# Keys and values exchange a ring slot, ScalarE makes the query copies, the first sampled sequence is peeled

**Trace summary.** The page is one execution under the profiler, slowest core; times in us unless marked ns, Lnnn a source line. Parts: engine busy times, 40 slices in busy tenths (PEclk is TensorE's granted clock), DMA queues, the critical chain, the costliest instruction groups (busy, mean ns, idle before and its releaser), DMA issues.

```text
span 1857.8 us, 27829 instructions
## 1 busy us (share of the span) xinstructions
PE 1717.1 (92%) x10995; PEld 1083.4 (58%) x10995; DVE 526.8 (28%) x1164; ACT 242.6 (13%) x619; POOL 153.7 (8%) x274
## 2 busy tenths in 40 slices
PE   7899999999999999996888999999689989999997
PEld 4466666666667786764666777777533333333334
DVE  3110000000018754456555121111313223332233
ACT  2010000000001200211222200000221111111113
POOL 1001111111112000240000000000010000000000
PEclk9899999999999999997999999999799999999999
DMA  9999877776624433646999795333599999999981
GB/s 338 398 382 343 301 261 295 283 274 250 247 92 152 155 104 116 229 180 225 354 392 391 293 355 206 95 148 124 211 410 426 428 428 428 428 428 427 428 359 51
DMA packets 157868, 531.13 MB, mean 286 GB/s; under 512 B 19909, under 2 KB 64107, under 8 KB 136187
## 3 DMA queue, kind: packets, MB, share of 16 engines
q1 hardware_dynamic: 128834, 432.24, 60.2%
q0 software_dynamic: 18176, 97.15, 14.0%
q10 hardware_dynamic: 10786, 0.75, 0.5%
HBM read 510.95 MB, written 19.15 MB: 285 GB/s over the span
## 4 chain that ended last, share of the span: by engine, by line
PE 66%; DMA 12%; issue 12%; SPq 3%; DVE 3%; POOL 1%; DVEq 1%; POOLq 1%; ACT 1%; ACTq 0%
PE ps L712 63%; DMA ring<-in_w_up_e_dram 6%; PE ps L722 3%; DMA xT<-in_w_ada_dram 2%; DMA xT<-in_w_in_dram 2%; DMA ring<-in_w_ada_dram 1%; SPq L437 1%; SPq L431 1%; POOL work L592 1%; POOLq L591 1%; DVE ring L1954 0%; DVE work L1571 0%; DVEq L2260 0%; DVE work L1580 0%; DMA ring<-in_cache_k_dram 0%
## 5 line engine op out<-in xcount | busy, mean ns | idle before, releaser
L712 PE MATMUL ps<-hT,ring 128*128 128x288 f32 x2304 | 586.9, 411 | 4.8 <-PE ps L712 3.3
L712 PEld LDWEIGHTS ps<-hT,ring 128*128 128x128 f32 x2304 | 430.3, 190 | 168.4 <-issue 56.8
L712 PE MATMUL ps<-ring,work 128*64 128x512 f32 (+1 forms) x1408 | 335.5, 626 | 14.6 <-DVE work L1580 6.6
L712 PE MATMUL ps<-z,ring 128*128 128x288 f32 (+1 forms) x1040 | 257.2, 409 | 4.5 <-PE ps L712 2.7
L712 PEld LDWEIGHTS ps<-z,ring 128*128 128x128 f32 x1040 | 197.5, 191 | 63.4 <-issue 6.6
L1580 DVE COPY z<-ps 128x288 f32<-128x288 f32 (+5 forms) x70 | 47.6, 686 | 535.2 <-PE ps L712 526.4
L712 PEld LDWEIGHTS ps<-ring,work 128*64 128x64 f32 (+1 forms) x1408 | 97.1, 136 | 174.0 <-issue 160.8
L1577 DVE SCALAR_TENSOR_TENSOR xT<-ps,modT,xT 128x256 f32<-128x256 f32 x144 | 63.7, 479 | 183.4 <-PE ps L712 183.3
L1363 ACT ACTIVATE z<-ps 128x512 f32<-128x512 f32 (+3 forms) x79 | 44.0, 607 | 517.0 <-PE ps L712 513.1
L1363 ACT ACTIVATE work<-ps 128x288 f32<-128x288 f32 (+2 forms) x57 | 27.7, 486 | 601.9 <-PE ps L712 601.9
L712 PE MATMUL ps<-work,z 128*128 128x288 f32 (+3 forms) x418 | 87.3, 372 | 10.8 <-DVEq L2203 7.3
(11 more groups left out here) (236 smaller groups left out, 1001.3 us busy)
## 6 DMA issues: line engine op xcount, KB each, us to landing
ring<-in_w_in_dram SPq DMA_DIRECT2D x36, 2048.0 KB, 14.2
ring<-in_w_down_e_dram SPq DMA_DIRECT2D x32, 2048.0 KB, 18.1
ring<-in_w_up_e_dram SPq DMA_DIRECT2D x24, 2048.0 KB, 19.4
ring<-in_w_ada_dram SPq DMA_DIRECT2D x16, 2048.0 KB, 16.9
z<-in_w_ada_dram POOLq DMA_DIRECT2D x32, 1024.0 KB, 7.8
xT<-in_w_ada_dram POOLq DMA_DIRECT2D x32, 1024.0 KB, 7.0
ring<-in_cache_v_dram SPq DMA_DIRECT2D x64, 512.0 KB, 5.8
ring<-in_cache_k_dram SPq DMA_DIRECT2D x64, 512.0 KB, 5.9
```

Source lines behind the costliest of these rows:

```text
L712: return nc.tensor.matmul(o, lhsT, rhs, start=start, stop=stop, skip_group_check=free)
```

**Timings so far.**

| | before |
|---|---|
| median of 3 runs | 1856.55 us (1850.34 to 1860.96) |
| profiled execution, own time | 1859.33 us |
| its span | 1857.8 us |
| PE busy | 1717.1 us, 92% |
| DVE busy | 526.8 us, 28% |
| ACT busy | 242.6 us, 13% |
| bytes moved | 531.13 MB, mean 286 GB/s |

**Task.**

```python
def fox_sample(q, k_new, v_new, logf_new, cache_k, cache_v, cache_logf, page_table):
    k_past = cache_k[page_table].reshape(DB, -1, H, Dh)      # 8 sequences, 8 pages of 128 rows, 8 heads of 128
    v_past = cache_v[page_table].reshape(DB, -1, H, Dh)
    ...
    s_past = jnp.einsum('bqhd,bkhd->bhqk', q, k_past).astype(jnp.float32) * scale
    s_past = s_past + Fn[..., None] + R[:, :, None, :]
    s_new = jnp.einsum('bqhd,bkhd->bhqk', q, k_new).astype(jnp.float32) * scale
    s_new = s_new + Fn[..., :, None] - Fn[..., None, :]
    s_new = jnp.where(jnp.tril(jnp.ones((T, T), dtype=bool))[None, None], s_new, -jnp.inf)
    p = jax.nn.softmax(jnp.concatenate([s_past, s_new], axis=-1), axis=-1).astype(v_new.dtype)
    return (jnp.einsum('bhqk,bkhd->bqhd', p[..., :P], v_past)
            + jnp.einsum('bhqk,bkhd->bqhd', p[..., P:], v_new))
```

**Patch.** The second half of the keys goes to slot 3 and the second half of the values to slot 1. VectorE no longer makes the sixteen query copies and the two copies into `r_turn`; ScalarE does, the former after heads 5 and 7 of prompt attention. The scores of the new tokens are issued by TensorE inside the last head of prompt attention, and VectorE takes them in and makes the first transpose there too. The first sequence stands before the loop, without a weighing, and its late gate tile stands ahead of the turning of its probabilities. The late gate's first weight is issued ahead of the second sequence's keys. The up weights 1 and 3 exchange slots too.

```diff
-            pages(0, 2, lead(2))
-            pages(0, 3, lead(3))
+            pages(0, 2)
+            pages(0, 3)
             store_gate(20)
             store_gate(21)
             pages(0, 0)
             store_gate(22)
             store_gate(23)
             pages(0, 1)
-            pages(1, 0)
-            pages(1, 1)
             sp.wait_ge(sem("r_turn_ready"), 1)
             late_gate_weights(0)
+            pages(1, 0)
+            pages(1, 3)
             with sp.Fori(0, DB - 2) as b:
                 pages(b + 2, 0)
-                pages(b + 2, 1)
+                pages(b + 2, 3)
                 late_gate_weights(b + 1)
                 pages(b + 1, 2)
-                pages(b + 1, 3)
+                pages(b + 1, 1)
@@ TensorE
                 if i >= 1:
+                    if i == H_B:
+                        for g in range(2):
+                            for c in range(4):
...
+                        last.then_inc(reach("s_new_ready"), 1)
                     h = i - 1
                     pe.wait_ge(sem("fox_prob"), h + 1)
...
             pe.wait_ge(sem("q4_ready"), 1)
-            for half in range(2):
-                pe.wait_ge(sem(f"kv_full{2 + half}"), 128)
-            with pe.Fori(0, DB) as b:
+            score(0)
+            late_gate(0)
+            turn_probs(0)
+            with pe.Fori(1, DB) as b:
                 score(b)
                 weigh_values(b - 1)
                 turn_probs(b)
@@ ScalarE
                 last.then_inc(sem("fox_exp"), 1)
+                if h in (5, 7):
+                    act.wait_ge(sem("kv_stored"), 6 * 16)
+                    for part in ((0, 1), (2, 3))[h // 7]:
+                        for a in range(4):
+                            last = f(q4[32 * a:32 * a + 32, :, part, :], qb[32 * part:32 * part + 32, :, TP:T], ACT.Copy)
+                if h == 7:
+                    last.then_inc(sem("q4_ready"), 1)
                 keep_gates(*((), (), (20,), (), (21,), (), (22,), (23,))[h])
+            act.wait_ge(*step("s_new_ready"))
+            for g in range(2):
+                act.wait_ge(sem(f"r_rep_full{g}"), 64)
+                last = f(r_turn[:, g, :].rearrange("p (a n i) -> p a n i", a=4, n=NPG), r_rep[:, g, :].rearrange("p (n a i) -> p a n i", n=NPG, a=4), ACT.Copy)
+            last.then_inc(sem("r_turn_ready"), 1)
@@ VectorE, last head of prompt attention
                     v.sem_inc(sem("fox_prob"), 1)
+                    if i == H_B:
+                        v.wait_ge(sem("oa_final"), 1)
+                        turn_keys(0, 0, 1, False)
                     v.wait_ge(sem("fox_turned"), h + 1)
...
                     copy(probT[:, h % 2, :], ps[:, 3, 0:3 * P]).then_inc(sem("fox_pt"), 1)
+                    if i == H_B:
+                        score_new()
...
+            turn_keys(0, 1, 4, False)
```

More of the change, by code:

```diff
@@ L304, in freed, with up_place @@
         def freed(n):
-            return place(n) + 1 + (EXTRA + lead(n % SLOTS) if n >= UP and n % SLOTS < 4 else 0)
-        def lead(s):
-            return 1 if s in (2, 3) else 0
+            return place(n) + 1 + (EXTRA if n >= UP and n % SLOTS < 4 else 0)
         def freed_for_pages(s):
-            return place(UP + s) + 1 + lead(s)
+            return place(UP + s) + 1
+        KEYS, VALUES = (0, 3), (2, 1)
+        def up_place(n):
+            return UP + {1: 3, 3: 1}.get(n, n)
         def filled(n):
@@ L426, in gates_back, with pages @@
                                  gates_kept[:, (part * KT + 4 * g) * T:(part * KT + 4 * g + 4) * T]).then_inc(sem(f"gates_back{g % 2}"), 16)
-            def pages(b, s, used_before=0):
-                name = ("cache_k", "cache_v")[s // 2]
+            def pages(b, s):
+                name, half = ("cache_k", KEYS.index(s)) if s in KEYS else ("cache_v", VALUES.index(s))
                 for n in range(4):
-                    pg = sp.value_load(ptab[0:1, ds(b * NPG + (s % 2 * 4 + n), 1)], min_val=0, max_val=io["cache_k"].shape[1] - 1)
+                    pg = sp.value_load(ptab[0:1, ds(b * NPG + (half * 4 + n), 1)], min_val=0, max_val=io["cache_k"].shape[1] - 1)
                     if n == 0:
@@ L435, in pages @@
                             sp.wait_ge(*step("gla_scratch_free"))
-                        sp.wait_ge(sem(f"ring_free{s}"), b + (freed_for_pages(s) - used_before))
+                        sp.wait_ge(sem(f"ring_free{s}"), b + freed_for_pages(s))
                     sp.dma_start(slot(s)[:, n * 1024:(n + 1) * 1024],
@@ L453, in _ @@
             pages(0, 1)
-            pages(1, 0)
-            pages(1, 1)
             sp.wait_ge(sem("r_turn_ready"), 1)
             late_gate_weights(0)
+            pages(1, 0)
+            pages(1, 3)
             with sp.Fori(0, DB - 2) as b:
                 pages(b + 2, 0)
-                pages(b + 2, 1)
+                pages(b + 2, 3)
                 late_gate_weights(b + 1)
                 pages(b + 1, 2)
-                pages(b + 1, 3)
+                pages(b + 1, 1)
             def up_weights(n):
-                sp.wait_ge(sem(f"ring_free{(UP + n) % SLOTS}"), freed(UP + n))
+                at = up_place(n)
+                sp.wait_ge(sem(f"ring_free{at % SLOTS}"), freed(at))
                 src = io[("w_up_a", "w_up_b")[n % 2]][0, :, n // 2 * 512:(n // 2 + 1) * 512]
-                sp.dma_start(slot(UP + n).rearrange("p (k n) -> p k n", k=8),
-                             src.rearrange("(k p) n -> p k n", p=P)).then_inc(sem(f"ring_full{(UP + n) % SLOTS}"), 16)
+                sp.dma_start(slot(at).rearrange("p (k n) -> p k n", k=8),
+                             src.rearrange("(k p) n -> p k n", p=P)).then_inc(sem(f"ring_full{at % SLOTS}"), 16)
             late_gate_weights(DB - 1)
@@ L473, in _ @@
             pages(DB - 1, 2)
-            pages(DB - 1, 3)
+            pages(DB - 1, 1)
             for i in range(3):
@@ L1046, in _ @@
                 if i >= 1:
+                    if i == H_B:
+                        for g in range(2):
+                            for c in range(4):
+                                h = 4 * g + c
+                                o = ps[32 * c:32 * c + 32, 0, g * TS:(g + 1) * TS]
+                                mm(o, qb[:, h, TP:T], kb[:, h, TP:T], True, False)
+                                last = mm(o, ident[0:H_B, h:h + 1].to_broadcast([H_B, TS]), fT[:, TP:T], False, True)
+                        last.then_inc(reach("s_new_ready"), 1)
                     h = i - 1
@@ L1069, in _ @@
             pe.wait_ge(sem("fox_out"), H_B)
[L1070 to L1076, removed]
             pe.wait_ge(*step("s_new_copied"))
@@ L1112, in weigh_values @@
                 for half in range(2):
-                    pe.wait_ge(sem(f"kv_full{2 + half}"), b * 64 + 128)
+                    pe.wait_ge(sem(f"kv_full{VALUES[half]}"), b * 64 + 64)
                     for g in range(2):
@@ L1117, in weigh_values @@
                                 h = 4 * g + c
-                                v = slot(2 + half)[:, (n % 4) * 1024 + h * P:(n % 4) * 1024 + (h + 1) * P]
+                                v = slot(VALUES[half])[:, (n % 4) * 1024 + h * P:(n % 4) * 1024 + (h + 1) * P]
                                 last = mm(ps[32 * c:32 * c + 32, 6 + g, 0:P], pTS[:, g, n, 32 * c:32 * c + 32], v, n == 0, False)
-                    last.then_inc(sem(f"ring_free{2 + half}"), 1)
+                    last.then_inc(sem(f"ring_free{VALUES[half]}"), 1)
                 for g in range(2):
@@ L1148, in up_tiles @@
                     g, kind, t = n // 8, n // 4 % 2, n % 4
-                    at = UP + 2 * g + kind
+                    at = up_place(2 * g + kind)
                     if t == 0:
@@ L1584, in _ @@
                             ("up_bank_free", 8), ("gate_up_read", 1),
-                            ("merged", 1), ("o_all_ready", 2), ("pt_copied", 5), ("kv_full2", 64), ("kv_full3", 64),
+                            ("merged", 1), ("o_all_ready", 2), ("pt_copied", 5), ("o_b_ready", 1),
                             *((f"ring_free{s}", 1) for s in range(SLOTS)), *((f"spare_free{n}", 1) for n in range(len(spare))),
@@ L1912, in _, with turn_keys, score_new @@
             v.sem_inc(reach("f_tok_copied"), 1)
+            def turn_keys(b, first=0, last=4, again=True):
+                for n in range(first, last):
+                    g, half = n // 2, n % 2
+                    if g == 0:
+                        v.wait_ge(sem(f"kv_full{KEYS[half]}"), b * 64 + 64)
+                    if again:
+                        v.wait_ge(sem("s_scored"), b * 2 + (g - 1))
+                    nc.vector.transpose(kT[:, g, 4 * half:4 * half + 4], slot(KEYS[half]).rearrange("p (n g e) -> p n g e", n=4, g=2)[:, :, g]).then_inc(sem("keys_turned"), 1)
+                    if g == 1:
+                        v.wait_ge(sem("keys_turned"), b * 4 + (n + 1))
+                        v.sem_inc(sem(f"ring_free{KEYS[half]}"), 1)
+            def score_new():
```

(15 more changed lines are left out.)

**Predicted.** TensorE's idle time at the head's hand-over, then transfers in the loop (392 GB/s, 24 us a turn), were taken as bounds. Of 18 us saved, 13 to 18 would reach the end: 1856.5 - 14.5 = 1842 us, range 1834 to 1851.

**Effect.** The edit hardly moved the run time (-0.3%).

The changed kernel took 1850.87 us (median of 20 runs, 1846.47 to 1860.63) against 1856.85 us for the kernel before (20 runs, 1850.34 to 1861.59): a ratio of 0.997, 95% interval 0.9959 to 0.9982. That is 6.0 us faster, or 0.3%, where 14.5 us were forecast. The profiled execution took 1849.86 us, and its span is 1848.4 us.

A forecast was written before the change was run, and what follows sets the result against it.

The forecast's parts named there:

- The first scores: Head, first sequence: scoring starts at about 844 us, 7.5 us earlier than 851.27, after three transposes from about 841.
- The second ones: Second sequence's scores on TensorE: start near 864.5 us and not at 882.64, 18 us earlier.
- the wait for the first late weight: First late gate on TensorE: its 4.76 us wait goes, the weight being issued some 15 us earlier.
- The delay in the last head: Last head of prompt attention: the first transpose moved there fills TensorE's 1.44 us wait and may delay it 1 to 2 us.
- The way to the other side: Pages find queues full, loop ends as before; delayed head, ScalarE copies and first fetch add 4 us: 1860; slower 0.04.
- the third sequence's keys 7 us earlier: SyncE's queue: these keys, issued at 873.04 before, can be issued at about 866, only 7 us earlier.
- five saturated turns of 24 us: Loop from 866 us: five transfer-bound turns end near 986, where the seventh turn's keys went out at about 1000 before.

**Why the prediction was wrong.**

**The main cause.** TensorE was ready for the second sequence 14.9 us earlier, but the transfers were not. The third sequence's keys went out only 3.3 us earlier. The late gate of the second turn then waited 5.10 us for its weight of 1 MB (the late weight, of which each turn loads one), that SyncE issued at 875.75 us, behind those keys, though its buffer was free at 864.91. The second turn took 31.53 us where it had taken 19.29 before, and the third turn gave a part back, 23.72 us where it had taken 28.45 before. From then on both kernels are held by transfers, and 5.1 us (the trace) or 6.0 us (the medians) of the forecast 14.5 were left. The late weight's place in the queue is one part of this, shown by a run: with that one weight issued ahead of those keys the second turn took 24.13 us and the kernel 1846.54 us, a ratio to before of 0.9938 (0.9917 to 0.9958) against 0.997 (0.9959 to 0.9982) for the change as made. The time of 1850.87 us lies inside the forecast range, at its upper end, but a gain of more than 0.5% had been given a chance of 0.83 and it was 0.3%.

**The first scores: right. The second ones: 3 us late.** The prediction had the first scores near 844 us and the second ones near 864.5; they came at 840.75 and 864.87. That the second number agrees is luck. Both traces are measured here from one fixed point, the start of the turning of the next to last head of prompt attention, which that execution happened to reach 2.84 us earlier (830.16 against 833.00). On that footing the first scores are 7.7 us ahead (7.5 forecast), but the second ones 14.9 (18 forecast). The forecast let the wait for the first late weight go entirely; 1.80 us of it stayed, and TensorE waited 1.05 us for ScalarE ahead of the second scores. With the slots exchanged back alone the first scores waited 11.84 us for keys and the kernel took 1857.97 us, no faster than before (1856.42).

**The delay in the last head: right.** One to two us were allowed. From that point to the end of VectorE's last copy of the head there were 6.6 us before (833.00 to 839.63) and 8.1 after (830.16 to 838.28), so 1.5 us. The way to the other side that the prediction named, pages that are asked for closer together and find the queues full, was half right: the transfers took back more than half of what TensorE had gained, but the copies between two exponentials cost nothing that shows.

**The step that failed: the third sequence's keys 7 us earlier, and from there five saturated turns of 24 us.** The forecast had the keys issued at 866 us by the clock of the trace before, 33.0 us from the fixed point, and the eighth sequence's keys (it calls them the seventh turn's) at 986 against 1000, 14 us earlier. The queue's timeline shows the third and the eighth keys after, and then the eighth keys before:

```profile
866.86 8.67 SPq L439 DMA_DIRECT2D ring<-in_cache_k_dram  x8
989.65 9.19 SPq L439 DMA_DIRECT2D ring<-in_cache_k_dram  x8
```
```profile
998.53 8.53 SPq L437 DMA_DIRECT2D ring<-in_cache_k_dram  x8
```

In us from each trace's fixed point, with the two runs that changed one order in the queue:

| issue of the keys of sequence | before | the change | second keys ahead of the first late weight | second late weight ahead of the third keys |
|---|---|---|---|---|
| 3 | 40.0 | 36.7 | 33.2 | 36.8 |
| 4 | 68.2 | 62.5 | 66.0 | 58.8 |
| 5 | 92.4 | 86.3 | 90.5 | 84.0 |
| 8 | 165.5 | 159.5 | 163.7 | 157.0 |
| end of the last late gate | 213.1 | 208.0 | 209.4 | 202.8 |

So 6.0 us were gained where the forecast had 14. Of the 8 us between them, 3.7 are the third keys (36.7 and not 33.0), 2.8 are the five turns (122.8 us and not 120; the first took 25.8, the other four 24.2 each), and 1.5 are the number for before (998.53 and not 1000).

The third keys were late because the second sequence's keys, issued behind the first late weight, held them up: VectorE waited 2.59 us until their second half had landed at 862.1. Meanwhile hardly anything could be fetched, and from 860 to 868 us the transfers ran dry:

```profile
860.00:868.00 8.00, 6.57 (x154) 4.97 (x152) 5.72 (x3) 2.58 (x6) 0.59 (x1) 1.00 0.12 36
```

The last two numbers are the DMA share, 0.12, and 36 GB/s. The forecast counted on both at once, a first late weight that is there in time and second keys that land early. The queue gave one or the other. With the second keys ahead of that weight, and first issued at the same 12.8 to 12.9 us from the point, the third keys did go out at 33.2 us, where the forecast had them, but TensorE waited 11.50 us for the weight, the fourth keys went out at 66.0 and not at 62.5, and the kernel took 1855.84 us, no faster than before. And the forecast left out that every later late weight stands in the same queue, behind keys that wait for their slots.

The bytes agree with this account. These are the windows of the first 96 us from the fixed points, first of before and then of after. The last number is GB/s:

```profile
833.00:869.00 36.00, 21.93 (x477) 16.35 (x476) 24.32 (x41) 5.70 (x14) 0.00 (x0) 0.81 0.59 200
869.00:899.00 30.00, 27.12 (x471) 21.38 (x472) 14.61 (x15) 5.70 (x14) 0.59 (x1) 0.89 0.82 286
899.00:929.00 30.00, 23.96 (x458) 18.65 (x457) 17.15 (x15) 5.70 (x14) 0.54 (x1) 0.89 1.00 372
```
```profile
830.16:866.16 36.00, 28.52 (x434) 20.41 (x433) 21.61 (x24) 11.30 (x25) 0.49 (x1) 0.86 0.60 210
866.16:896.16 30.00, 22.47 (x397) 16.91 (x382) 15.55 (x15) 5.29 (x13) 0.11 (x1) 0.83 0.97 334
896.16:926.16 30.00, 27.53 (x740) 21.46 (x742) 13.33 (x14) 6.11 (x15) 1.08 (x2) 0.94 1.04 396
```

They add up to 26.9 MB before and 29.5 after, and the 2.5 MB between them are 6.4 us at the 392 GB/s of the later turns (an estimate). TensorE's 14.9 us were worth only what the transfers had moved by then.

**Where the loop's limit lies.** The 24.4 us of a turn are transfers, but not bytes alone. One transfer for each slot in place of four left the turn at 23.8 to 24.3 us and the whole at 1850.61, so the issues don't pace it. Half the bytes of the pages took 2.1 us off a turn. One late weight for all sequences took 3.6 us off, and the kernel to 1821.43 us. The late weight costs twice: it occupies the transfers, and TensorE waits for it 2.5 to 3.5 us in each later turn but the last. The Trainium skill, page "DMA: Bandwidth & Descriptors", section "Anatomy of one DMA — SWDGE (gpsimd) path", says that any wait on a semaphore happens on the issuing sequencer before dispatch. The trace agrees: the late weight, ready to go at 864.91, was issued at 875.75, when SyncE had passed the waits and issues of the keys.

**The wait costs more than its length.** In the changed kernel the late gate after the 5.10 us of waiting took 10.53 us, without a wait 7.93. The granted clock, the third number from the end in the window from 884 us on, stood at 0.53 of full speed, near the 1.2 GHz of the lower level:

```profile
884.00:888.00 4.00, 2.06 (x4) 1.51 (x5) 3.85 (x3) 0.00 (x0) 0.00 (x0) 0.53 0.96 333
```

Wait and slower matmuls together are 7.7 us (5.10 + 2.60), about what the second turn saved with the late weight ahead of the keys (31.53 - 24.13 = 7.4). The next turn took more than half of that back (28.01 us where it had been 23.72).

**What stays open.** How much the late weight's place costs isn't settled: with the second one ahead of the keys the queue is 2.5 us ahead for all later turns, the end of the stretch 5.2 us, the medians 4.3 and the ratios 5.9. The single traces differ in the late turns by how long a wait and how low a clock each late gate meets: the last turn before the final one took 25.86 us in the changed kernel and 21.58 in that run. So a stretch read from one trace is good only to a few us. For the same reason it isn't settled why putting the slots back costs 3.9 us in the trace and 7.1 in the medians, or putting the second keys ahead of the first late weight 1.4 and 5.0. No run had the forecast 14.5 us with all the transfers kept; what order of the queue would give them is not shown.

**What to carry to other kernels.**

An engine that stands still may be letting the transfers get ahead; before counting its wait as a saving, look at what the next turn had in store because of it (here keys issued 9.6 us before they were scored), and forecast the next turn without that store. In a queue that is served in order, follow each transfer from the moment its buffer is free to the moment it is issued: a small urgent one behind larger ones that wait for slots makes an engine wait, and putting it first makes the larger ones later. Where transfers bound the loop behind, ask of a shorter head how many more bytes have crossed by its end.

**What the runs showed of the hardware.**

The 1.05 MB of the late weight, in pieces of 512 bytes, cost 3.6 us in a turn that transfers bound with it and without it (24.4 at a DMA share of 1.05, 20.8 at 1.03). That is about 290 GB/s, an estimate by this difference, while the pages, in pieces of 4 KB, moved at 410 GB/s in the run with one late weight. The Trainium skill, page "DMA: Bandwidth & Descriptors", section "Why small descriptors are slow (HBM only)", gives each packet a fixed overhead of about 3 cycles beside one for every 32 bytes. By that page's figures 512 bytes take 19 cycles for 16 of data, an estimate of 16% of loss, and 4 KB 131 cycles for 128, 2%. The runs show about 29% of loss against the 4 KB pieces, about twice what these estimates give.

SyncE's issues of keys took 1.1 us each with the transfers idle or full (eight in 8.5 to 9.2 us in nearly every turn), and cutting their number to a quarter was worth nothing.
